# Activation blocks and rounded weights moved to other remainders of the 128-byte line, stage by stage

**Profile.** How to read it: one execution, slowest core, us unless ns; L and a number is a source line. 1 busy time by engine, 2 the same in 40 slices (tenths; PEclk the granted TensorE clock), 3 DMA queues, 4 the chain that set the end, 5 groups by cost and what they waited for, 6 DMA issues and landing times. The chain is left out here.

```text
span 3632.2 us, 54534 instructions
## 1 busy us (share of the span) xinstructions
PE 3397.7 (94%) x21679; PEld 3038.0 (84%) x21679; DVE 2547.2 (70%) x3107; ACT 1897.6 (52%) x2074; POOL 106.8 (3%) x57
## 2 busy tenths in 40 slices
PE   5989899899897899999999998997788999999999
PEld 5989899899887688888888887995688999968887
DVE  7867566487764788888888876644754887595665
ACT  3544444263643676776767764543533444564544
POOL 1000000010000011011101100000000000000000
PEclk9999999999997999999999998998899999999999
DMA  7730366458022699999999984541043555405554
GB/s 264 276 116 4 123 247 226 162 188 282 6 94 93 233 364 359 361 359 364 362 355 360 365 320 168 180 174 42 20 154 117 182 182 179 140 1 173 193 194 156
DMA packets 291526, 739.23 MB, mean 204 GB/s; under 512 B 12818, under 2 KB 12819, under 8 KB 285587
## 3 DMA queue, kind: packets, MB, share of 16 engines
q1 hardware_dynamic: 291346, 736.79, 57.2%
HBM read 735.69 MB, written 1.05 MB: 203 GB/s over the span
## 5 line engine op out<-in xcount | busy, mean ns | idle before, releaser
L2182 DVE TENSOR_TENSOR weight_ring_low<-weight_ring,weights_high 128x2048 fp32r<-128x2048 f32 x224 | 507.9, 2308 | 103.3 <-ACT weights_high L2119 103.3
L2119 ACT ACTIVATE weights_high<-weight_ring 128x2048 fp32r<-128x2048 f32 x224 | 415.7, 1908 | 1.9 <-DMA weight_ring<-in_moe_w 1.9
L2047 PE MATMUL psum_all<-weight_ring_low,expert_in_turn_high 128*128 128x512 f32 x896 | 353.8, 395 | 0.0
L3320 PE MATMUL psum_all<-peer_h_high,expert_rows_high 128*128 128x256 f32 x1024 | 291.0, 284 | 5.0 <-DVE expert_rows_low L3368 5.0
L3320 PE MATMUL psum_all<-peer_h_low,expert_rows_high 128*128 128x256 f32 x1024 | 290.7, 284 | 0.0
L3320 PE MATMUL psum_all<-peer_h_high,expert_rows_low 128*128 128x256 f32 x1024 | 290.6, 284 | 0.0
L463 PE MATMUL psum_all<-h_high_projections,high_projections 128*128 128x256 f32 x960 | 273.5, 285 | 12.0 <-DVE h_low_projections L329 9.7
L463 PE MATMUL psum_all<-h_low_projections,high_projections 128*128 128x256 f32 x960 | 270.8, 282 | 0.0
L463 PE MATMUL psum_all<-h_high_projections,weight_ring_low 128*128 128x256 f32 x960 | 269.8, 281 | 0.0
L2182 DVE TENSOR_TENSOR weight_ring_low<-weight_ring,first_weights_high 128x2048 fp32r<-128x2048 f32 x112 | 257.7, 2341 | 2.1 <-ACTq L2150 2.1
L3342 ACT ACTIVATE expert_rows_high<-expert_rows 128x1024 fp32r<-128x1024 f32 x128 | 135.3, 1058 | 193.1 <-PE psum_all L3320 191.0
(11 more groups left out here) (656 smaller groups left out, 9397.1 us busy)
## 6 DMA issues: line engine op xcount, KB each, us to landing
weight_ring<-in_moe_w SPq DMA_DIRECT2D x336, 1024.0 KB, 5.1
weight_ring<-in_w_in SPq DMA_DIRECT2D x48, 2048.0 KB, 8.5
expert_rows<-in_peer_down SPq DMA_DIRECT2D x128, 512.0 KB, 3.3
expert_rows<-in_peer_up SPq DMA_DIRECT2D x128, 512.0 KB, 3.2
weight_ring<-in_ffn_halves SPq DMA_DIRECT2D x42, 1024.0 KB, 6.1
branch_out<-in_ada_w SPq DMA_DIRECT2D x64, 512.0 KB, 9.9
weight_ring<-in_w_out SPq DMA_DIRECT2D x6, 2048.0 KB, 8.4
weight_ring<-in_ada_w SPq DMA_DIRECT2D x4, 2048.0 KB, 14.0
```

The lines of the kernel that those rows point to most:

```text
L2047: mm = pe.matmul(k.ps[:, q, :], x[:, c], w[:, c], start=(c == 0 and n == 0), stop=(c == KC - 1 and n == 2))
L2119: act.activation(high[q][:, h * HALF:(h + 1) * HALF], k.ring[:, q, h * HALF:(h + 1) * HALF], ACT.Copy).then_inc(high_made[q], 1)
L2182: dve.tensor_tensor(k.low[:, q, part], k.ring[:, q, part], high[q][:, part].bitcast(F32), ALU.subtract).then_inc(low_made[q], 1)
L3320: mm = pe.matmul(half(k.ps, 2 * (s % 3)), w, x[:, c], start=(c == 0 and q == 0), stop=(c == KC - 1 and q == 2))
```

**Old kernel.**

- time, median of 3: 3633.22 us
- the profiled execution, time / span: 3634.27 / 3632.2 us
- mean granted TensorE clock, share of full: 0.966
- TensorE (PE) busy: 3397.7 us, 94%
- weight loads (PEld) busy: 3038.0 us, 84%
- VectorE (DVE) busy: 2547.2 us, 70%
- ScalarE (ACT) busy: 1897.6 us, 52%
- HBM read: 735.69 MB, 203 GB/s over the span

**Computes.**

```python
proj = h @ w_in                                   # projections, layers 0 and 1
f = (jax.nn.silu(h @ w1) * (h @ w3)) @ w2         # feed-forward ("ffn"), layer 0
proj = u @ w_in[layer]                            # second input projection ("second_in")
q = (hn @ w_query)                                # peer queries
act = jax.nn.gelu(jnp.einsum('bld,blhkd->blhk', hb, u), approximate=False)   # peer values
out = jnp.einsum('blhk,blhkd->bld', coef, vv)     # peer mix
```

**Modification.** A helper, `line_up`, puts a small unused tile in front of the next one so that its address leaves a given remainder by 128. No instruction is added or removed. Worked out from the sizes of the tiles, the remainders by 128 go like this:

| stage | rounded weights | low weights (ring) | h_high | h_low |
|---|---|---|---|---|
| projections, layer 0 | 64 | 0 | 64 to 0 | 64 to 0 |
| feed-forward, up | 64 | 0 | 64 to 96 | 64 to 96 |
| projections, layer 1 | 64 to 0 | 0 | 64 | 64 |
| second input projection | 64 | 0 | 64 | 64 to 0 |
| peer queries | 64 | 0 | 64 | 64 |
| peer values | 0 | 0 | 0 to 64 | 0 to 64 |

`hidden_in` goes from 0 to 64, and the tables with the constants from 64 to 0; the tiles behind them ("arena") keep their remainder of 64.

```diff
+    def line_up(self, name, phase, ctx=None):
+
+        gap = (phase - self.next_at()) % 128
+        if gap:
+            self.sb(f"gap_{name}", [P, gap // 4], ctx=ctx)
...
+LINE_UP = {'projections0': (0, 0), 'projections1': (64, 64), 'ffn': (96, 96), 'second_in': (64, 0)}
...
 class Norm:
     def __init__(self, k, name, src, norm, h, ctx):
         self.k, self.src, self.h, (self.scale, self.shift) = k, src, h, norm
+        high_at, low_at = LINE_UP.get(name, (64, 64))
+        k.line_up(f"h_high_{name}", high_at, ctx)
         self.high = k.sb(f"h_high_{name}", [P, KC, T], F32R, ctx=ctx)
+        k.line_up(f"h_low_{name}", low_at, ctx)
         low_at = -(-k.nc.sbuf_base // 32) * 32
         self.low = k.sb(f"h_low_{name}", [P, KC, T], F32R, ctx=ctx)
...
+        k.line_up(name, 0 if name == "projections1" else 64, ctx)
         high = k.sb(f"high_{name}", [P, H, SLOT], F32R, ctx=ctx)
         nm = Norm(k, name, src, norm, h, ctx)
...
+        k.line_up("ffn", 64, ctx)
         high = k.sb("ffn_high", [P, R, 2, HALF], F32R, ctx=ctx)
...
         nm = Norm(k, "ffn", k.xT, norm, k.h, ctx)
+        k.line_up("ffn_silu", 64, ctx)
...
-        self.h_high = units("peer_h_high", PEER_RAW + PEER_HIGH, 2, F32R, [P, KC, T])
+        self.h_high = k.nc.alloc_sbuf_tensor_at("peer_h_high", [P, KC, T], F32R, offset=k.ring_at + (PEER_RAW + PEER_HIGH) * 4096 + 64)
...
     k.xT = k.sb("residual", [P, KC, T])[:]
+    k.line_up("hidden", 64)
     k.h_at = -(-k.nc.sbuf_base // 32) * 32
     k.h = k.sb("hidden_in", [P, KC, T])[:]
...
     k.select = k.sb("select_rows", [P, 2 * COPY], F32R)
+    k.line_up("arena", 64)
```

**Outcome.** Run time went down by 0.66%.

The changed kernel takes 3610.02 us (median of 4 runs, 3607.11 to 3611.3) against 3632.72 us for the kernel before, timed beside it (3631.8 to 3635.43): ratio 0.9934, 95% interval 0.9922 to 0.9946. The span of the profiled execution falls from 3632.2 to 3609.1 us, 23.1 us.

A forecast was written before the change was run, and what follows sets the result against it. The prediction took TensorE to bound the kernel wherever the change acts. It summed 5.2 us from the peer values and 3.2 us from the projections to 8.4 us, and predicted 3625 us, range 3613 to 3632.

The forecast's parts named there:

- sum of 8.4 us: Whole kernel: 5.2 us from the peer values plus 3.2 us from the projections; nothing counted for other named stages, tables and norms.
- TensorE bounds the kernel, so a shorter spacing goes straight to the end: Peer values: TensorE busy 349.26 of 350 us, its only wait 0.3 us, so shorter spacing of products shortens the kernel.
- The peer values pay for a common home of weights and activations, 1.7 ns x 3072 = 5.2 us: Peer values: weights and activations both at remainder 0 cost spacing; blocks at 64 bring 120.1 to about 118.4 ns.
- the other stages' 118.4 ns: Spacing expected for the peer values, near the 118.5 and 118.3 ns of second input projection and feed-forward layer.
- The projections would come down to 118.4 ns, 3.2 us: Projections of both layers, from 119.4 and 119.6 ns: 1.2 ns x 1440 + 1.0 ns x 1440, if new homes help.
- The new homes at 0 and 96 would cost 1.7 ns in other stages (the other side, 3641 us): Peer values gain nothing; 1440 + 1344 + 1728 products elsewhere lose 7.7 us; chance of slower 0.05.

**Why the prediction was wrong.**

The forecast was 3625 us, with a range of 3613 to 3632; 3610.02 us was measured.

**The main cause** of the gain is one that the forecast didn't count: the experts' stage, 4032 matmuls of 512 columns, got faster because everything behind the set-up moved 128 bytes against the weight ring. With one unused tile of 128 bytes ahead of the stages' tiles and nothing else changed, the kernel took 3619.36 us against 3632.72, and the experts, from first to last start, 951.1 us in place of 966.2. With these tiles 384 bytes further than in the changed kernel, at their old remainder by 256, the experts were back at 969.2 us.

**The step that failed** is the list of what moves, and with it the sum: the forecast went by remainders by 128, where the experts' tiles keep theirs, and so its sum of 8.4 us has no term for that stage. The stage brought 14.5 of the 23.1 us. What sets the fast address apart from the slow one there, in these runs, is the remainder by 256: 232.7 ns from start to start with activations and rounded weights at 0 and the ring at 128, 228.7 ns with all three at 128. Moving only the activations gave 231.7 ns, only the rounded weights 233.9 ns. So it is for the larger part luck that the kernel got faster, as was forecast.

**TensorE bounds the kernel, so a shorter spacing goes straight to the end**: this held. The experts' 14.5 us and the peer values' 7.0 us together make 21.5 of the 23.1 us that the span lost.

**The peer values pay for a common home of weights and activations, 1.7 ns x 3072 = 5.2 us**: this held for the stage as a whole, and the size was low. The spacing went from 120.1 to 117.8 ns and the stage from 371.5 to 364.5 us, 7.0 us less; the other stages' 118.4 ns, taken as the goal, held steps that are not back to back. With the rows moved by 64 bytes as well, to share the home of both blocks again, the stage took 371.5 us as before; so a common home costs here also away from remainder 0. It isn't each matmul's own two operands that decide: with `peer_h_low` alone moved, the step between the two matmuls of `peer_h_high` fell from 120.1 to 118.3 ns, though no operand of either had moved.

**The projections would come down to 118.4 ns, 3.2 us**: this failed. Their two stretches gave 119.4 and 119.6 ns before and 119.4 and 119.7 after, and the experts behind them start at 1199.5 us in both traces. Busy time over count in a stretch with waits and other work in it had been read as a cost of addresses. From start to start these matmuls were at 117.8 ns in both layers of the kernel before already (steps over 200 ns left out), which is what the peer values reach now. The projections do depend on the address, but by another remainder: with the changed kernel's set-up gaps left out, its blocks of layer 0 stood at 0 by 256 in place of the ring's 128 (the rounded weights at 192 in place of 64), and the step was 115.7 ns. The set-up gaps, meant to keep remainders by 128, had taken this away in the changed kernel.

**The new homes at 0 and 96 would cost 1.7 ns in other stages (the other side, 3641 us)**: this didn't happen in the changed kernel; the feed-forward layer and the second input projection stay at 118.2 and 118.5 ns, and the projections of layer 0 at 119.4.

The Trainium skill, "SBUF — State Buffer", section "SBUF: two separate sides", says that TensorE's, ScalarE's and VectorE's own ports never wait for anyone. No run here shows whether a port waited; what the traces show is that the same loads and matmuls of the experts ran at 232.7 or 228.7 ns by address alone.

What stays open: by what part of the memory or of the engine the address acts, whether `moe_silu`, `moe_hidden` and the other tiles of the experts' stage take part, and whether 256 bytes are the whole period there. No run moved that stage by 256 bytes as a whole, and at the same remainders by 256, 512 bytes further, its step was 233.6 ns and not 232.7. For the projections of layer 0 the step of 115.7 ns was seen in two kernels with one and the same arrangement; blocks and rounded weights weren't moved one by one.

**What to carry to other kernels.**

In the stages that TensorE bounds here, the homes of its operands inside 256 bytes were a knob of one or two per cent. So try an unused tile of 64 or 128 bytes ahead of such a stage, and judge by the step from start to start. When any tile is moved, list every stage behind it, by remainders of 256 and more and not only of the line that the change has in mind. A spacing worked out as busy time over count is the step from start to start only in a stretch without waits and other work.

**What the runs showed of the hardware.**

- The address of float32r operands changes the spacing of matmuls with no instruction changed: 120.0 or 117.8 ns in steady state for 256 columns in the peer values, 117.8 or 115.7 in the projections of layer 0, and 232.7 or 228.7 ns on average over the experts for 512 columns. The middle of each of these stages ran at a granted clock of 1.00 in every pair compared.
- The best arrangement differs between stages. Peer values, 256 columns: rows and blocks at one home (all at 128, or all at 192 by 256) are the slow case, 371.5 us. Experts, 512 columns: one home for all, 128 by 256, is the only fast case measured, 951 to 953 us. In the peer mix, 512 columns too, one home at 128 or at 192 gave 226.7 ns alike.
- The cost doesn't belong to single pairs of operands. With one block of two moved, the peer values gave 5.1 or 3.8 of 7.0 us, and with both 7.0; and with `peer_h_low` moved, the step between two matmuls whose operands all stayed in place fell too, from 120.1 to 118.3 ns.
- The Trainium skill, "TensorE: Matmul & The Clock Gate", section "Back-to-back issue gap", gives 262 cycles for 256 columns and 518 for 512 for a single, isolated matmul at the full clock. At 2.4 GHz the peer values' 117.8 ns are 283 cycles, and the 226.7 ns of the experts' steady steps after the change 544: by this estimate the streams of loads and matmuls stay 21 and 26 cycles above that. The 115.7 ns of the projections of layer 0 are 278 cycles, 16 above.
